# Another order for the last block's chain of stages, and 88 identity products on TensorE

**Profiler page.** How to read it: one execution, slowest core, us unless ns; L and a number is a source line. 1 busy time by engine, 2 the same in 40 slices (tenths; PEclk the granted TensorE clock), 3 DMA queues, 4 the chain that set the end, 5 groups by cost and what they waited for, 6 DMA issues and landing times.

```text
span 983.6 us, 15324 instructions; the slowest of 8 cores (967.3 to 983.6 us)
## 1 busy us (share of the span) xinstructions
PE 568.0 (58%) x5522; PEld 282.3 (29%) x5522; DVE 639.0 (65%) x1742; ACT 448.3 (46%) x1121; POOL 304.4 (31%) x264
## 2 busy tenths in 40 slices
PE   8899984574555566443655544653567367633333
PEld 7788751231221122211422201320233033300000
DVE  3666137857865877545655679478764987596444
ACT  4766335746654653633333433362444354542222
POOL 0000003443352433321132353433433344434330
PEclk9899996775786576657766755685757575955555
DMA  8676538999999999999999799999999988879995
GB/s 238 180 206 199 165 122 253 335 343 340 329 334 342 333 336 327 314 321 336 329 322 326 257 330 350 324 338 338 336 337 318 333 314 292 281 282 330 345 340 218
DMA packets 49916, 294.84 MB, mean 300 GB/s; under 512 B 8472, under 2 KB 10016, under 8 KB 18864
## 3 DMA queue, kind: packets, MB, share of 16 engines
q0 software_dynamic: 37008, 251.75, 75.5%
q1 hardware_dynamic: 12832, 42.11, 14.0%
HBM read 310.54 MB, written 0.52 MB: 316 GB/s over the span
## 4 chain that ended last, share of the span: by engine, by line
DMA 33%; PE 25%; DVE 22%; ACT 12%; issue 6%; another core or an unknown queue 1%; POOL 0%; POOLq 0%; SPq 0%; DVEq 0%; ACTq 0%
DMA ring<-in_pk_uv,ew_eidx 31%; PE accA L827 6%; DVE ring L1536 6%; DVE accB L1536 2%; DMA da_w<-in_da_w 2%; ACT ew_xrep L1228 2%; ACT ew_gelu L1240 2%; PE cb L970 2%; PE cb L706 2%; ACT L1240 1%; ACT ew_diag L1244 1%; PE cb L985 1%; ACT L1092 1%; ACT da_E L1092 1%
## 5 line engine op out<-in xcount | busy, mean ns | idle before, releaser
L563 POOL DMA_INDIRECT ring<-in_pk_uv,ew_eidx x256 | 302.6, 1182 | 657.5 <-PE accA L827 447.4
L827 PE MATMUL accA<-ring,ew_diag 128*32 128x256 f32 x2048 | 236.2, 555 | 335.5 <-ACT ew_diag L1244 329.7
L1536 DVE SCALAR_TENSOR_TENSOR ring<-ring,ew_xrep 128x1024 f32<-128x1024 f32 x192 | 232.5, 1223 | 148.0 <-DMA ring<-in_pk_uv,ew_eidx 146.3
L1240 ACT ACTIVATE ew_gelu<-ew_sel,ew_h 128x32 f32<-128x32 f32 x256 | 81.8, 319 | 322.6 <-DVE ring L1536 245.5
L827 PEld LDWEIGHTS accA<-ring,ew_diag 128*32 128x32 f32 x2048 | 54.2, 131 | 486.2 <-ACT ew_diag L1244 432.2
L1536 DVE SCALAR_TENSOR_TENSOR accB<-ring,ew_xrep 128x1024 f32<-128x1024 f32 x64 | 78.9, 1232 | 34.7 <-DMA ring<-in_pk_uv,ew_eidx 31.6
L1244 ACT ACTIVATE ew_diag<-ew_gelu,ew_gates 128x32 f32<-128x32 f32 x256 | 82.3, 321 | 9.2
L1228 ACT ACTIVATE ew_xrep<-ew_x 32x256 f32<-32x256 f32 x128 | 52.8, 413 | 3.5 <-DVE ew_x L1672 1.8
L1544 DVE TENSOR_TENSOR da_whl<-da_w,da_whl 128x1024 fp32r<-128x1024 f32 x24 | 29.3, 1222 | 23.3 <-ACT da_whl L1066 23.2
L1240 ACT ACT_TABLE_LOAD x32 | 41.1, 1283 | 0.6
L1066 ACT ACTIVATE da_whl<-da_w 128x1024 fp32r<-128x1024 f32 x24 | 25.5, 1061 | 25.7 <-DMA da_w<-in_da_w 25.5
(11 more groups left out here) (268 smaller groups left out, 1025.1 us busy)
## 6 DMA issues: line engine op xcount, KB each, us to landing
da_w<-in_da_w SPq DMA_DIRECT2D x24, 512.0 KB, 4.9
ew_sw_w<-in_sw_w SPq DMA_DIRECT2D x8, 640.0 KB, 28.2
da_wo<-in_da_w_o SPq DMA_DIRECT2D x8, 512.0 KB, 6.0
ring<-in_pk_uv,ew_eidx POOLq DMA_INDIRECT x256
ew_wo<-in_sw_w_o SPq DMA_DIRECT2D x8, 512.0 KB
ew_wq<-in_pk_wq SPq DMA_DIRECT2D x8, 512.0 KB
ew_wq<-in_pk_wq SPq DMA_DIRECT2D x1, 3072.0 KB, 12.7
da_x_stage<-in_x_t SPq DMA_DIRECT2D x4, 512.0 KB, 10.0
```

The lines of the kernel that those rows point to most:

```text
L563: pool.indirect_dma_start(out=ring[s % RING], out_offset=None, in_=a["pk_uv"], in_offset=bass.IndirectOffsetOnAxis(ap=eidx[:, m % 2, k:k + ...
L827: pe.matmul(accA[quad, m % 2, 0:W], diag[:, s % 4], ring[s % RING][:, D:][:, cols], start=(k == 0), stop=(k == STEPS - 1)).then_inc(pv_don ...
L1240: act.activation(spread[:, s % 4], sel[:], ACT.Gelu, scale=h[:, m % 2, at]).then_inc(gelu_done, 1)
L1536: dve.scalar_tensor_tensor(out=u_times_x, in0=u, scalar=1.0, in1=xrep[:, b], op0=ALU.mult, op1=ALU.mult, accum_out=h[:, b, k:k + 1]).then_ ...
```

**Old kernel.**

| what | value |
|---|---|
| median of the timed runs | 986.45 us |
| the profiled execution | 985.46 us |
| its span, slowest core (3) | 983.6 us |
| spans of the 8 cores | 967.3 to 983.6 us |
| PE / DVE / ACT / POOL busy | 568.0 / 639.0 / 448.3 / 304.4 us |
| DMA, mean over the span | 300 GB/s |
| DMA share of the chain that ended last | 33% (31% the gathers) |
| dots on VectorE (L1536) | 256, 1.23 us each |

**Task.**

```python
def peer(x, w_query, sub_keys, u_emb, v_emb):
    ...
        q = (xb @ w_query).reshape(Tb, PK_HEADS, 2, PK_KEY_DIM // 2)
        sc = jnp.einsum('thcd,hcnd->thcn', q, sub_keys, preferred_element_type=jnp.float32)
        s1, i1 = lax.top_k(sc[:, :, 0], K)
        s2, i2 = lax.top_k(sc[:, :, 1], K)
        ...
        top_s, pos = lax.top_k(cand, K)
        eidx = jnp.take_along_axis(cidx, pos, axis=-1)
        g = jax.nn.softmax(top_s, axis=-1)
        u = u_emb[eidx]
        hval = jax.nn.gelu(jnp.einsum('thkd,td->thk', u, xb, preferred_element_type=jnp.float32), approximate=False)
        w = (g * hval).astype(xb.dtype)
        return jnp.einsum('thk,thkd->td', w, v_emb[eidx])
```

**Modification.** On all three engines the chain of block 7 gets other places among the steps; no stage changes in itself. The keys are turned before the queries are projected, VectorE makes the keys before the queries, the routing parts that make the first indices come three steps earlier, and the sums and norm of block 6 go from steps 223 and 227 to 232 and 235. TensorE gets four products of the identity with itself after each of the steps 194 to 215 (k = 2 to 23 of block 6), into a PSUM bank that holds nothing at that time; ahead of the first, TensorE waits until block 5's sums were added (`joined`).

```diff
     "pe": {
...
-        195: [("queries", 3, 0), ("queries", 3, 1), ("turn_keys", 3)], 197: [("turn_queries", 3)],
-        200: [("window_scores", 3)], 202: [("turn_exps", 3)], 204: [("window_values", 3)], 206: [("turn_output", 3)],
-        207: [("output", 3, 0), ("output", 3, 1)], 210: [("turn", 7)],
-        211: [("route_queries", 3, 0), ("route_queries", 3, 1)], 213: [("turn_route_queries", 3)],
-        214: [("route", 7)],
+        195: [("turn_keys", 3), ("queries", 3, 0), ("queries", 3, 1)], 197: [("turn_queries", 3)],
+        199: [("window_scores", 3)], 201: [("turn_exps", 3)], 203: [("window_values", 3)], 204: [("turn_output", 3)],
+        205: [("output", 3, 0), ("output", 3, 1)], 207: [("turn", 7)],
+        208: [("route_queries", 3, 0), ("route_queries", 3, 1)], 210: [("turn_route_queries", 3)],
+        211: [("route", 7)],
     "act": {
...
-        195: [("keys_twice", 3)], 197: [("copy_queries", 3), ("keys_raw", 3)], 202: [("window", 3)],
-        204: [("copy_exps", 3)], 207: [("copy_output", 3)], 209: [("root", 7)], 211: [("copy_turned", 7)],
-        212: [("repeat_tokens", 7, 0)], 213: [("copy_route_queries", 3)],
-        214: [("route_queries", 3), ("repeat_tokens", 7, 1)], 215: [("route", 7)],
-        218: [("route_exp", 7, 0), ("repeat_tokens", 7, 2)], 220: [("repeat_tokens", 7, 3)], 223: [("root", 8)],
-        228: [("route_exp", 7, 1)],
+        195: [("keys_twice", 3)], 196: [("keys_raw", 3)], 197: [("copy_queries", 3)], 201: [("window", 3)],
+        203: [("copy_exps", 3)], 205: [("copy_output", 3)], 207: [("root", 7)], 208: [("copy_turned", 7)],
+        209: [("repeat_tokens", 7, 0)], 210: [("copy_route_queries", 3)],
+        211: [("route_queries", 3), ("repeat_tokens", 7, 1)], 212: [("route", 7)], 215: [("repeat_tokens", 7, 2)],
+        217: [("repeat_tokens", 7, 3)], 218: [("route_exp", 7, 0)], 228: [("route_exp", 7, 1)], 233: [("root", 8)],
     "dve": {
...
-        186: [("route", 6, 4)], 187: [("route", 6, 5), ("route", 6, 6)], 191: [("route", 6, 7)],
-        192: [("add_sums", 5), ("moments", 6)], 193: [("route", 6, 8)], 194: [("norm", 6), ("choose", 3)],
-        195: [("route", 6, 9)], 200: [("keys_values", 3), ("queries", 3)], 202: [("window", 3)],
-        207: [("window_values", 3)], 209: [("add_window", 3), ("moments", 7)], 210: [("norm", 7)],
-        216: [("route", 7, 0), ("route", 7, 1)], 217: [("route", 7, 2)], 218: [("route", 7, 3)],
-        221: [("route", 7, 4)], 223: [("route", 7, 5), ("add_sums", 6), ("moments", 8)], 225: [("route", 7, 6)],
-        227: [("norm", 8)], 228: [("route", 7, 7)], 229: [("route", 7, 8)], 230: [("route", 7, 9)],
+        186: [("route", 6, 4)], 187: [("route", 6, 5), ("route", 6, 6)], 190: [("route", 6, 7)],
+        191: [("route", 6, 8)], 192: [("add_sums", 5), ("moments", 6)], 194: [("norm", 6), ("choose", 3)],
+        195: [("route", 6, 9)], 197: [("keys_values", 3)], 199: [("queries", 3)], 201: [("window", 3)],
+        205: [("window_values", 3)], 207: [("add_window", 3), ("moments", 7), ("norm", 7)],
+        213: [("route", 7, 0), ("route", 7, 1)], 214: [("route", 7, 2)], 215: [("route", 7, 3)],
+        218: [("route", 7, 4)], 223: [("route", 7, 5)], 225: [("route", 7, 6)], 228: [("route", 7, 7)],
+        229: [("route", 7, 8)], 230: [("route", 7, 9)], 232: [("add_sums", 6), ("moments", 8)], 235: [("norm", 8)],
+FILLERS = {6: range(2, 24)}
+FILLERS_EACH = 4
...
                     for stage, *arguments in between[k]:
                         do[stage](*arguments)
+                    if k in FILLERS.get(m, ()):
+                        if k == FILLERS[m].start:
+                            pe.wait_ge(joined, m)
+                        for _ in range(FILLERS_EACH):
+                            pe.matmul(accA[:, (m + 1) % 2, 0:P], ident[:], ident[:], start=True, stop=True)
```

**Predicted.** Gathers of expert rows were taken to set the pace, with about 14 us of lost transfer time recoverable from 800 to 880 us. The sum 986.5 - 3 - 1.5 was rounded to 981.5 us, range 972 to 991.

**Outcome.** New time over old: 1.008, so slower.

| | median of all runs | ratio to the kernel before, 95% interval |
|---|---|---|
| before | 986.31 us (20 runs) | |
| after | 993.84 us (20 runs) | 1.008 [1.0057, 1.0103] |

The change made the kernel 0.8% slower, about 8 us.

A forecast was written before the change was run, and what follows sets the result against it.

The forecast's parts named there:

- the 3 us among them: Routing of block 7 moved three steps up: net 3 us gained, most of 4.6 us less some 2 us.
- some 2 us would be lost to a fuller ring: Block 7's chain: fewer steps between the stages leave the ring fuller, so some 2 us come back as loss.
- The gain at the making of the indices: While block 7's indices are made: three dots and sums fewer ahead of them take away most of 4.6 us lost.
- a net 1.5 us: Identity products on TensorE: a faster clock for stages and sums, less the products' own time, gains roughly 1.5 us.
- the predicted 2.5 us: Window products, both lines: 5 us in all at 1.2 GHz would take half at 2.4 GHz, 2.5 us less.
- The price: TensorE: a product takes 0.22 us at 2.4 GHz, 0.45 at 1.2; 7 us falls where TensorE is the limit.
- The strongest way to slower: Clock falls despite the products, each step pays 1.8 us, chain ends 10 us later: 993 us; slower overall 0.18.

**Why the prediction was wrong.**

The prediction was a gain of about 5 us, with 981.5 us; the kernel became 0.8% slower, 993.84 us against 986.31 us. Its own terms give 982.0 us (986.5 - 3 - 1.5), and the 3 us among them is at most 2.6 us (4.6 - 2); neither slip changes the outcome.

**The main cause is the steps taken out of the chain.** The last block's chain of stages runs between steps of the expert layer, and each step hands a ring slot back to the gathers. The change makes the chain's first indices after 21 steps in place of 24. With the new order and no identity products, the first indices of block 7, counted from the first of the chain's products (those of the keys), came after 65.0 us instead of 67.0 us: three steps fewer saved 2.0 us. The three steps were not saved, only put behind: between the first and the second indices lay 14 steps in 36.2 us in place of 11 in 28.3 us, 2.6 us a step both times. The balance is 7.9 - 2.0 = 5.9 us later at the same step, and that kernel took 1.0046 times the time of before [1.0015, 1.0077], some 4.5 us. Moving the stages back to their old steps, with everything else of the new order kept, brought the time back to a ratio of 1.0007 [0.9985, 1.003]; moving them up with everything else old gave 1.0063 [1.0039, 1.0087]. Between these last two kernels the same account holds: first indices 2.0 us sooner (67.8 and 65.7 us), second 5.6 us later (96.2 and 101.8 us). Why the chain hardly shortens can be read in its phases: its stages wait for one another across engines (the softmax, the products' copies, the norm), and steps between them fill such waits. That the waits are what holds each phase was read from the traces and not tried stage by stage, nor was it tried which of the moved stages costs the most.

**The point that some 2 us would be lost to a fuller ring** had this mechanism right and the size wrong: three steps out of the chain cost 7.9 us behind it.

**The gain at the making of the indices was the failed step.** The prediction took a hole in the DMA share (0.39 from 865 to 870 us on core 3) for a wait for block 7's indices, and credited the earlier routing with most of 4.6 us. The waits of the gather queue on that core of the kernel before, 840 to 900 us (engine, line, what it waited for: us in total, times, longest), tell otherwise:

```profile
POOL ring L563 <- PE accA L827: 33.5, 12, 5.9
POOL ring L563 <- issue: 3.5, 9, 0.9
POOL ring L563 <- DVE ew_eidx L1442: 1.2, 1, 1.2
```

The indices cost one wait of 1.2 us; 33.5 us were waits for TensorE's sums, which give the slots back. Core 3's timelines of VectorE, TensorE and the gather queue show what the hole is:

```profile
858.96 0.49 DVE L1385 MAX8 ew_top<-ew_sc 128x8 f32<-128x128 f32 x2 [3.85 <-ACT ew_sc L1210]
...
864.38 1.23 DVE L1536 SCALAR_TENSOR_TENSOR accB<-ring,ew_xrep 128x1024 f32<-128x1024 f32 x1
...
866.44 1.08 PE L827 MATMUL accA<-ring,ew_diag 128*32 128x256 f32 x8 [5.82 <-ACT ew_diag L1244]
...
868.42 1.12 POOL L563 DMA_INDIRECT ring<-in_pk_uv,ew_eidx  x1 [5.91 <-PE accA L827]
870.77 1.20 POOL L563 DMA_INDIRECT ring<-in_pk_uv,ew_eidx  x1 [1.23 <-DVE ew_eidx L1442]
```

VectorE waits 3.9 us for the routing's scores and then works 5.4 us without a break on the routing's first two parts (L1385 and what follows); only then does it make the next dot (L1536). ScalarE's diagonal and TensorE's sum wait for that dot, and the gather queue for the sum, 5.9 us. So the hole does belong to the making of the indices, but through the dots that stand behind it in VectorE's queue, not through a gather that lacks its indices. The change leaves these two parts in one piece, and the wait stayed, here on core 7 after the change, the last gather ahead of the indices:

```profile
861.66 1.12 POOL L567 DMA_INDIRECT ring<-in_pk_uv,ew_eidx  x1 [5.49 <-PE accA L831]
```

In the kernel before, block 7's first gather was issued 0.8 us after its indices were ready on all 8 cores, having waited 1.2 us for them, so that is about all that earlier indices could give. With the new order and no products the first indices lay ready for 7.8 us before that gather was issued, on every core, because three gathers of block 6 and their slots came first: a lead that was paid for and not used.

**The identity products** were to hold the clock at 2.4 GHz and gain a net 1.5 us. The clock was held: from 800 to 880 us the granted clock was 0.86 as a mean over the cores, 0.66 before. Of the gain only part came. The products with the window's values (L949 before, L953 after) took 299 ns a record on all 8 cores after; before, they took 448 ns on five cores, 336 ns on one and 299 ns already on two. Both of the stage's lines together took 4.9 us on core 3 before (827.23 to 832.17 us), 2.9 us on core 7 after (824.55 to 827.46 us) and 2.9 us on core 7 before (817.69 to 820.62 us). So the stage's gain is 2 us where the clock had been low, not the predicted 2.5 us, and nothing on core 7. The price was mis-sized too. One product took 0.30 us at 2.4 GHz, not 0.22 us, and TensorE's timeline of core 7 after shows where it falls:

```profile
808.06 0.44 PE L917 MATMUL cb<-ew_ident,ew_window_q 128*128 128x128 f32 x2
808.33 1.06 PE L1062 MATMUL accA<-ew_ident 128*128 128x128 f32 x8
809.32 0.64 PE L831 MATMUL accA<-ring,ew_diag 128*32 128x256 f32 x8
809.89 1.16 PE L1062 MATMUL accA<-ew_ident 128*128 128x128 f32 x8
810.98 0.64 PE L831 MATMUL accA<-ring,ew_diag 128*32 128x256 f32 x8
811.83 0.93 PE L927 MATMUL cb<-ew_kT,ew_q_rot 64*128 64x192 f32 x8 [0.21 <-DVE ew_q_rot L1727]
```

Two sums follow each other at 1.66 us (809.32 to 810.98), though one takes 0.64 us, because four products, 1.16 us together, stand between them in TensorE's queue. When the engine comes back from a stage and has several steps to catch up, each costs a microsecond more. The estimate was scaled from the sums, whose stationary operand has 32 columns, while the products load 128; that the loads make the difference was not tried. By the Trainium skill ("TensorE: Matmul & The Clock Gate", section "LDWEIGHTS (loading the stationary operand)") a weight load's time goes by the number of columns of the stationary operand; the trace agrees in direction, though not in proportion, with 111 ns a load record for the sums and 199 ns for the products on core 7 after.

How much the products cost in time is less sure than the cost of the order. With the products alone, in the old order, the kernel took 1.0049 times [1.0007, 1.009] the time of before, but of the eight times behind that, five (987.91 to 991.14 us) lie among those of the kernel before and three at 997.40 to 999.99 us. On top of the new order they moved the second indices from 101.2 to 103.3 us and the ratio from 1.0046 to 1.0058 [1.0021, 1.0095] on the same chip, which the times do not resolve. Whether the two parts add up cannot be told from these runs.

**The strongest way to slower**, told with 993 us, had the time but not the reason, so its nearness to 993.84 us is luck: it let the clock fall in spite of the products. It did not fall; and the order alone, which it took for a gain, lost 4.5 us.

**What to carry to other kernels.**

Work interleaved between the stages of a chain that waits on itself is cheap while it fills the chain's waits, here 0.7 us a step; pulling the chain up by some steps only moves those steps behind it, where they cost their full price, here 2.6 us each. Measure both ends: how long the chain took, and how much other work was done in it. Before a chain is hurried, look in the waits of whoever uses its result for how long that wait is: here it was 1.2 us, and the hole in the DMA share beside it was a wait for ring slots, behind 5.4 us of unbroken routing work on VectorE. Cutting that work into smaller parts was not tried. Filler work behind every step also lies in the bursts in which TensorE has to catch up; whether it pays when it is put only where the engine waits was not tried either.

**What the runs showed of the hardware that was not expected.**

- An identity product of 128 by 128 in f32 took 0.30 us at 2.4 GHz, nearly half as long as a step's four 256-column sums with 32-column stationary operands together (0.64 us).
- From 800 to 880 us the granted clock, as a mean over the cores, was 0.66 before, 0.79 with two products a step and 0.86 and 0.89 in two profiles with four. The second indices came no earlier with two (104.6 us, against 103.9 and 103.3 us with four), each from one profile.
- The window products were slower at the lower clock by 1.5, not by 2: 448 ns a record on five cores before, 299 ns on all 8 after.
